# A block-triangular inversion on 64x64 products: both token halves in one piece

## The chip, the cores and the metric

One core of one Trainium2 chip runs the whole kernel. The metric is the device time of one execution in microseconds (us), the median of several runs. Engines: PE is TensorE, DVE VectorE, ACT ScalarE, POOL GpSimd, SP SyncE. PE's clock is granted at one of two levels, 1.2 or 2.4 GHz; the profile gives the mean grant of a stretch as a share of the full one.

## The reference, cut to what matters

The model is one layer of a decoder: an input projection, sliding-window attention and an RWKV-7 recurrence side by side, a merge, and a mixture of 32 experts. The change lies in the recurrence, for 8 heads of dimension 64:

```python
def step(S, inp):
    r_t, w_t, k_t, v_t, a_t, b_t = inp
    sa = jnp.einsum('bhij,bhj->bhi', S, a_t)
    S = S * w_t[:, :, None, :] + sa[..., None] * b_t[:, :, None, :] + v_t[..., None] * k_t[:, :, None, :]
    return S, jnp.einsum('bhij,bhj->bhi', S, r_t)
```

The kernel takes 128 tokens at a time. Within such a block the terms `sa` depend on each other through a strictly triangular matrix per head, so the kernel needs the inverse of (identity minus that matrix), for 8 heads, for each of the two halves of 64 tokens.

## The kernel before, in words

The program runs its stages one after another: norm and transposes, the projection, the mixer (`mix`), the merge, the router, the experts, the combination. All data is float32. `mix` handles nine blocks of 128 tokens: block 0 by itself (`first`), blocks 1 to 7 in a hardware loop, block 8 by itself (`last_block`, without preparation of a next block). Each engine has its own instruction stream, in program order, and the streams meet at semaphores; `s["tup"]`, `s["x1"]`, `s["x1c"]`, `s["yy"]` and `s["tinit"]` are those of the inversion. No planner orders the work: the order is the one written in each engine's `body`.

The inverse is built by doubling. `Tm` holds the inverse of the diagonal blocks of size 2, 4, 8, 16, 32 in turn (`LEVELS`), `TT` its transpose, and `TF` receives the final transposed inverse. A tile has the 128 token rows on the partitions: rows 0 to 63 are the first half of the tokens, rows 64 to 127 the second, and 8 heads (4 pairs of 2) times 64 columns beside each other. The halves are inverted independently. Five levels per block (`PASSES`; three in block 0), each with these steps:

- X1 (L1044): the product of the triangular matrix with `Tm`, 64x64 by 64x64, 8 heads and 2 halves, into banks 3 and 4 (one per half);
- the transposes of `Tm` (L1048), from level 1 on, into banks 7 and 2;
- ACT copies X1 (L649) and the transposes (L652) to memory;
- yy (L1059): the product of the two copies, into banks 5 and 6;
- DVE's masked copy (`copy_predicated`) of the off-diagonal part of yy into `Tm` (L838), or at the last level into `TF` (L842).

Before the change every one of these steps is issued once for each half g, 8 products at a time, and each has its own semaphore count: the second half's X1 and transposes stand on PE between the first half's X1 and the first half's yy. The generator `quarters(*halves)` gives the order of the products. `rb` names the rows of the half and `re` those of e xor its place among the halves; so with one half the row group stays and the other alternates, and with both halves consecutive products have different row and column groups.

Between the levels each engine's stream holds other work that uses the waits. PE: the low-rank products of the next block (L955) behind level 0, the products for W (L1072, L1074) behind level 1, the transposes of W (L1081) behind level 2, the key sums (L962) behind level 3; inside level 4 the final turns (L1036), 16 products that transpose `Tm` into bank 1. DVE: behind level 0's initial updates (L821, L824) the reduction of the attention logits (L828 and three small operations to L831) ahead of the first update; behind update 1 the decays of the next block (L750 to L755), behind update 2 the keys (L763, L765), behind update 3, and ahead of update 4, the key norm (L770, L772), which waits for the key sums. ACT: tanh of the low-rank products (L609, L612) behind level 0, eight exponentials of the logits (L663) and the copy of W (L665) behind level 1, the exponentials of the decays (L617 to L621) and a copy of W (L670) behind level 2, staging of the next block's queries and keys (L593 to L597) behind level 3, the copy of the final turns into `TF` (L634) at level 4. Behind the update of `TF` come the three products with W and U (L1093), the outputs, and the attention's second part. `final_turned`, `final_turns` and `small` are local functions of the engines' streams.

The helper `products(m)`, `marks(m, l, g, kind)` and `updates(m)` turn block and level into semaphore counts. DMA in this stage is a bias table per block and zeros written to scratch by SP (L552 to L556); POOL resets `Tm` and `TT` (L918) and computes a bonus term.

## Time and profile before

| | us |
|---|---|
| median of 3 runs | 1760.02 |
| lowest and highest | 1758.44, 1768.93 |
| the profiled execution, its own time | 1764.77 |
| its span in the trace | 1762.8 |
| mean granted clock over the span | 0.92 |

The times of single instructions come from the profiled execution. A timeline row gives start and length in us, engine, line, operation, output and inputs by the program's names, shapes and the number of instructions merged into the row; in brackets the idle time of the engine before it and what released it. PE records are MATMUL (PE) and weight load (PEld); a float32 product is two records of each. `X_m` is X1 and `T_m`, `TT_m`, `TF_m` are the tiles named above. The ends of matmuls are modelled, and a few records are missing from a trace.

### The profile page before, as it was taken

To read this page: it belongs to the slowest core of one execution; us is meant where nothing else is said; L and a number is where in the kernel's file an instruction comes from. 1 tells how busy PE (TensorE), PEld (TensorE's weight loads), DVE (VectorE), ACT (ScalarE), POOL (GpSimd) and SP (SyncE) were. 2 spreads that over 40 slices of the span, in tenths; PEclk is the share of its full clock that TensorE was granted. 3 is DMA by queue.
4 is the path that set the end of the run, shared out by engine and by line. 5 is a ranking of instruction groups with operands and counts; after the bars stand their busy time and mean duration, and the time that the engine had idled before them with its cause. 6 is when DMAs were issued, how large, how long until landed. Compare 5 with 4: busy or idle time off the path is not lost. (4 is left out here: it accounts for less than half of the span.)

```text
span 1762.8 us, 29839 instructions
## 1 busy us (share of the span) xinstructions
PE 1534.3 (87%) x11358; PEld 1166.5 (66%) x11358; DVE 668.8 (38%) x1386; ACT 560.2 (32%) x1217; POOL 71.6 (4%) x94
## 2 busy tenths in 40 slices
PE   2899999999768888888888879979948999999966
PEld 2899999999657676676676667835534544455422
DVE  3433232111157466565655626414342111111116
ACT  6211111111144465465465452013311111111104
POOL 0000000000001100100110100000010000000011
PEclk9899999999877798888888889989968999999988
DMA  3311111222105045135236205523339999999955
GB/s 122 67 48 39 45 54 59 95 91 88 67 1 123 10 115 123 39 86 123 52 73 158 61 23 168 192 66 148 150 133 416 369 367 365 367 364 373 362 221 236
DMA packets 230948, 267.01 MB, mean 151 GB/s; under 512 B 147504, under 2 KB 193328, under 8 KB 217536
## 3 DMA queue, kind: packets, MB, share of 16 engines
q1 hardware_dynamic: 226240, 248.73, 42.8%
q0 software_dynamic: 4608, 16.78, 2.4%
q8 instruction: 83, 1.36, 0.3%
q14 instruction: 17, 0.14, 0.0%
HBM read 185.79 MB, written 79.69 MB: 151 GB/s over the span
## 5 line engine op out<-in xcount | busy, mean ns | idle before, releaser
L346 PE MATMUL proj_ps<-xh,wh 128*128 128x348 f32 x864 | 279.8, 324 | 7.9 <-DVE wl L395 7.9
L346 PE MATMUL proj_ps<-xh,wl 128*128 128x348 f32 x864 | 279.3, 323 | 0.0
L346 PE MATMUL proj_ps<-xl,wh 128*128 128x348 f32 x864 | 278.9, 323 | 0.0
L1719 PE MATMUL hh_ps<-w_gu,xT 128*128 128x512 f32 x512 | 228.4, 600 | 3.1 <-DMA w_gu<-in_e_up 3.1
L1719 PEld LDWEIGHTS hh_ps<-w_gu,xT 128*128 128x128 f32 x512 | 96.5, 193 | 112.5 <-issue 108.9
L346 PEld LDWEIGHTS proj_ps<-xh,wh 128*128 128x128 f32 x864 | 163.4, 189 | 8.2 <-DVE wl L395 8.2
L346 PEld LDWEIGHTS proj_ps<-xl,wh 128*128 128x128 f32 x864 | 163.7, 189 | 0.0
L346 PEld LDWEIGHTS proj_ps<-xh,wl 128*128 128x128 f32 x864 | 163.5, 189 | 0.0
L395 DVE TENSOR_TENSOR wl<-w_in_sb,wh 128x1024 fp32r<-128x1024 f32 x36 | 44.1, 1226 | 298.7 <-ACT wh L357 298.7
L1517 PE MATMUL h_ps<-wout,ms 128*128 128x512 f32 x256 | 114.4, 602 | 9.9 <-DMA aside<-in_c_aside 9.9
L1736 PE MATMUL y_ps<-w_dn,hT 128*128 128x512 f32 x256 | 115.3, 593 | 1.2 <-DVE y L1860 1.2
L1517 PEld LDWEIGHTS h_ps<-wout,ms 128*128 128x128 f32 x256 | 48.3, 193 | 65.7 <-issue 55.4
L1850 DVE SCALAR_TENSOR_TENSOR sg_e<-sg_e,hh_ps 128x256 f32<-128x256 f32 x32 | 13.5, 421 | 195.4 <-ACT sg_e L1781 195.4
L1044 PE MATMUL mix_ps<-T_m,mats 64*64 64x64 f32 x1376 | 62.2, 241 | 26.7 <-DVE T_m L838 16.7
L363 ACT ACTIVATE raw<-proj_ps 128x1044 f32<-128x1044 f32 x20 | 20.9, 1044 | 194.8 <-PE proj_ps L346 194.8
L1781 ACT ACTIVATE sg_e<-hh_ps 128x256 f32<-128x256 f32 x32 | 12.3, 384 | 214.1 <-PE hh_ps L1719 214.1
L1860 DVE COPY y<-y_ps 128x512 f32<-128x512 f32 x64 | 41.3, 686 | 98.0 <-PE y_ps L1736 98.0
L1736 PEld LDWEIGHTS y_ps<-w_dn,hT 128*128 128x128 f32 x256 | 46.4, 191 | 47.7 <-issue 47.7
L1044 PEld LDWEIGHTS mix_ps<-T_m,mats 64*64 64x64 f32 x1376 | 51.5, 150 | 35.2 <-issue 32.4
L368 ACT ACTIVATE raw<-proj_ps 128x1044 f32<-128x1044 f32 x16 | 16.7, 1044 | 141.9 <-PE proj_ps L346 141.9
L838 DVE COPY_PREDICATED T_m<-lev,mix_ps 64x512 f32<-64x512 uint8 x70 | 50.8, 725 | 28.0 <-PE mix_ps L1059 24.0
L1246 PE MATMUL mrg_ps<-ah,wh_m 128*128 128x512 f32 x128 | 50.6, 395 | 9.6 <-DVE al L1279 9.6
(315 smaller groups left out, 2416.2 us busy)
## 6 DMA issues: line engine op xcount, KB each, us to landing
w_gu<-in_e_gate SPq DMA_DIRECT2D x32, 1024.0 KB, 6.9
w_gu<-in_e_up SPq DMA_DIRECT2D x32, 1024.0 KB, 9.5
w_dn<-in_e_down SPq DMA_DIRECT2D x32, 1024.0 KB, 12.2
x_slots<-cT SPq DMA_DIRECT2D x48, 512.0 KB, 7.0
w_in_sb<-in_w_in SPq DMA_DIRECT2D x36, 512.0 KB, 3.9
xr<-x_slots SPq DMA_DIRECT2D x32, 512.0 KB, 13.3
y_rows<-y SPq DMA_DIRECT2D x32, 512.0 KB, 12.8
bias<-in_c_bias SPq DMA_DIRECT2D x8, 1088.0 KB, 5.8
```

The costliest lines, as they stand in the source:

```text
L346: last = pe.matmul(ps[:, u, g, 0:GROUP], a[:, u, k], b[:, k, cols], start=(k == 0 and a is wh and b is xh), stop=(k == KD - 1 and b is xl))
L363: act.activation(raw[:, u, 1:1 + TG].rearrange("p (g j) -> p g j", g=NGROUPS), ps[:, u, :, 0:GROUP], ACT.Copy).then_inc(ev, 1)
L368: act.activation(raw[:, u, 1:1 + TG].rearrange("p (g j) -> p g j", g=NGROUPS), ps[:, u, :, 0:GROUP], ACT.Tanh, scale=0.5).then_inc(ev, 1)
L395: v.tensor_tensor(wl[:, u], w[:, u], wh[:, u].bitcast(F32), ALU.subtract).then_inc(wl_done, 1)
L838: v.copy_predicated(Tm[half(g)], mask4(l, half(g)), split_ps(half(g))).then_inc(s["tup"], 1)
L1044: last = pe.matmul(bank[3 + b][re, of_pair(pr)], mats[rb, 2 * pr + e, 0, 0, rb], Tm[rb, pr, e], start=True, stop=True)
L1246: last = pe.matmul(ps[:, b], x[:, j % 2, k], y[:, k, rows], start=(k == b * K2 and x is wh and y is ah), stop=(k == (b + 1) * K2 - 1 and y ...
L1517: last = pe.matmul(ps_h[u][:, hf * 512:hf * 512 + 512], ms[:, u, k], wout[:, k, hf * 512:hf * 512 + 512], start=(k == 0), stop=(k == KD - 1))
L1719: last = pe.matmul(ps_h[:, u % 2].rearrange("p a f -> p (a f)"), xT[:, u % 2, k], w[:, u, :, k], start=(k == 0), stop=(k == KD - 1))
L1736: last = pe.matmul(ps_y[:, c], hT[:, u % 2, k], wd[:, u, k, c], start=(k == 0), stop=(k == FK - 1))
L1850: v.scalar_tensor_tensor(sg[:, u % 2], sg[:, u % 2], 1.0, ps_h[:, u % 2, 0], ALU.add, ALU.mult).then_inc(own, 1)
L1860: v.tensor_copy(y[:, u % 2, c], ps_y[:, c]).then_inc(ye, 1)
```

## The change

Each step of a level is issued once for both halves: PE issues all 16 products of X1 under one wait, in the order of `quarters(0, 1)`, then four transposes of 128x128 into bank 7, then all 16 products of yy under one wait. ACT makes one copy of X1 out of banks 3 and 4 and one of the transposes. DVE makes one masked copy over 128 partitions. The counts follow; bank 2 is no longer used by the inversion. The first product with `TF` waits for the whole update of `TF` instead of its first half, and a later wait for the second half goes. The sums and products computed are the same.

```diff
         def products(m):
-            return 2 * PASSES_0 + 2 * PASSES * m if not isinstance(m, int) or m >= 0 else 0
-        def marks(m, l, g, kind=0):
-            before = (4 * PASSES_0 - 1) + (4 * PASSES - 1) * m if not isinstance(m, int) or m >= 0 else 0
+            return PASSES_0 + PASSES * m if not isinstance(m, int) or m >= 0 else 0
+        def marks(m, l, kind=0):
+            before = 2 * PASSES_0 + 2 * PASSES * m if not isinstance(m, int) or m >= 0 else 0
...
         def updates(m):
-            return 2 + 2 * PASSES_0 + 2 * PASSES * m if not isinstance(m, int) or m >= 0 else 0
+            return 2 + PASSES_0 + (PASSES + 1) * m if not isinstance(m, int) or m >= 0 else 0
...
                 for l in range(PASSES_0 if first else PASSES):
-                    for g in range(2):
-                        act.wait_ge(s["x1"], marks(m, l, g))
-                        act.activation(X1[:, :, g], bank[3 + g][:, 0:PAIRS * HD].rearrange("p (a c) -> p a c", c=HD), ACT.Copy).then_inc(s["x1c"], 1)
-                        if l > 0:
-                            act.wait_ge(s["x1"], marks(m, l, g, 1))
-                            act.activation(TT[:, :, g], bank[7 if g == 0 else 2][:, 0:PAIRS * HD].rearrange("p (a c) -> p a c", c=HD), ACT.Copy).then_inc(s["x1c"], 1)
+                    act.wait_ge(s["x1"], marks(m, l))
+                    act.activation(X1[:, :, :, :], banks[:, 3:5, 0:PAIRS * HD].rearrange("p b (a c) -> p a b c", c=HD), ACT.Copy).then_inc(s["x1c"], 1)
+                    if l > 0:
+                        act.wait_ge(s["x1"], marks(m, l, 1))
+                        act.activation(TT[:, :, :, :].rearrange("p a b c -> p (a b c)"), bank[7][:, :], ACT.Copy).then_inc(s["x1c"], 1)
...
                 for l in range(1, (PASSES_0 if first else PASSES) + 1):
-                    for g in range(2):
-                        v.wait_ge(s["yy"], products(m) + 2 * (l - 1) + g + 1)
...
-                            v.copy_predicated(Tm[half(g)], mask4(l, half(g)), split_ps(half(g))).then_inc(s["tup"], 1)
...
+                    v.wait_ge(s["yy"], products(m) + l)
...
+                        v.copy_predicated(Tm[:, :, :, :], mask4(l, slice(0, P)), split_ps(slice(0, P))).then_inc(s["tup"], 1)
...
                 for l in range(PASSES_0 if first else PASSES):
-                    for g in range(2):
-                        pe.wait_ge(s["tup"], updates(m) + (1 if l == 0 else 2 + 2 * (l - 1) + g + 1))
-                        apart(pe)
-                        for pr, b, e, rb, re in quarters(g):
-                            last = pe.matmul(bank[3 + b][re, of_pair(pr)], mats[rb, 2 * pr + e, 0, 0, rb], Tm[rb, pr, e], start=True, stop=True)
+                    pe.wait_ge(s["tup"], updates(m) + (1 if l == 0 else 2 + l))
+                    apart(pe)
+                    for pr, b, e, rb, re in quarters(0, 1):
+                        last = pe.matmul(bank[3 + b][re, of_pair(pr)], mats[rb, 2 * pr + e, 0, 0, rb], Tm[rb, pr, e], start=True, stop=True)
+                    last.then_inc(s["x1"], 1)
+                    if l > 0:
+                        for pr in range(PAIRS):
+                            last = pe.transpose(wide_ps(7)[:, pr], Tm[:, pr].rearrange("p e c -> p (e c)"), ident[:, :])
                         last.then_inc(s["x1"], 1)
-                        if l > 0:
-                            for pr in range(PAIRS):
-                                last = pe.transpose(bank[7 if g == 0 else 2][:, of_pair(pr)], Tm[half(g), pr].rearrange("p e c -> p (e c)"), id64[half(g), :])
-                            last.then_inc(s["x1"], 1)
                     if l == PASSES - 1:
                         final_turns()
-                    for g in range(2):
-                        pe.wait_ge(s["x1c"], marks(m, l, g, 1 if l > 0 else 0))
-                        if l == 0:
-                            pe.wait_ge(s["tup"], updates(m) + 2)
-                        apart(pe)
-                        for pr, b, e, rb, re in quarters(g):
-                            x, y = (TT, X1) if l < PASSES - 1 else (X1, TT)
-                            last = pe.matmul(bank[5 + e][rb, of_pair(pr)], x[re, pr, b], y[re, pr, b], start=True, stop=True)
-                        last.then_inc(s["yy"], 1)
+                    if l == 0:
+                        pe.wait_ge(s["tup"], updates(m) + 2)
+                    pe.wait_ge(s["x1c"], marks(m, l, 1 if l > 0 else 0))
+                    apart(pe)
+                    for pr, b, e, rb, re in quarters(0, 1):
+                        x, y = (TT, X1) if l < PASSES - 1 else (X1, TT)
+                        last = pe.matmul(bank[5 + e][rb, of_pair(pr)], x[re, pr, b], y[re, pr, b], start=True, stop=True)
+                    last.then_inc(s["yy"], 1)
...
                 for g in range(2):
-                    pe.wait_ge(*((s["x1c"], marks(-1, 0, 0, 2)) if first else (s["tinit"], 2 * m + 1)))
+                    pe.wait_ge(*((s["x1c"], marks(-1, 0, 2)) if first else (s["tinit"], m + 1)))
...
                 for g in range(2):
                     pe.wait_ge(s["Uc"], 4 * i + g + 1)
-                    if not first:
-                        pe.wait_ge(s["tinit"], 2 * m + 2)
```

## Rows read from the trace of the kernel before

**Rows 1.** Windows by block, L821 to L821: PE, PEld, DVE, ACT, POOL, clock, DMA share, GB/s.

```profile
548.74:619.95 71.21, 60.11 (x773) 50.00 (x773) 39.00 (x82) 36.69 (x93) 4.84 (x7) 0.76 0.33 78
619.95:683.26 63.31, 52.01 (x773) 42.60 (x773) 38.97 (x81) 36.67 (x93) 4.92 (x7) 0.92 0.36 86
683.26:748.13 64.87, 54.33 (x773) 44.75 (x773) 38.98 (x82) 36.96 (x93) 4.91 (x7) 0.87 0.36 85
...
942.72:1003.79 61.07, 53.29 (x773) 44.12 (x773) 38.81 (x81) 35.14 (x90) 4.91 (x7) 0.89 0.62 138
```

**Rows 2.** Windows by level in the block of 683.26, same columns.

```profile
683.26:687.69 4.43, 3.04 (x80) 2.71 (x80) 4.03 (x7) 0.82 (x3) 0.00 (x0) 1.00 1.13 254
687.69:692.56 4.87, 4.01 (x79) 3.77 (x81) 4.67 (x10) 4.87 (x20) 0.00 (x0) 0.79 0.97 217
692.56:697.81 5.25, 5.25 (x92) 4.42 (x90) 3.31 (x10) 5.00 (x18) 0.00 (x0) 0.87 0.97 215
697.81:703.55 5.74, 5.29 (x100) 4.57 (x96) 1.83 (x5) 5.30 (x14) 0.00 (x0) 1.00 0.62 140
703.55:710.81 7.26, 6.40 (x104) 5.96 (x104) 1.44 (x2) 2.57 (x6) 0.00 (x0) 0.54 0.01 2
```

**Rows 3.** Window of L1021's own records in the same block: PE, PEld, clock, DMA share, GB/s.

```profile
681.62:682.08 0.46, 0.46 (x28) 0.46 (x32) 1.00 1.01 322
```

**Rows 4.** Timeline, several stretches: forms like those added, and one handover.

```profile
508.59 1.01 PE L1059 MATMUL mix_ps<-X_m,TT_m 64*64 64x64 f32 x32 [0.24 <-ACT X_m L649]
509.43 1.48 DVE L838 COPY_PREDICATED T_m<-lev,mix_ps 64x512 f32<-64x512 uint8 x2 [1.58 <-PE mix_ps L1059]
...
657.89 1.09 ACT L700 ACTIVATE pT<-mix_ps 128x512 f32<-128x512 f32 x2 [1.65 <-PE mix_ps L1139]
...
683.26 0.72 DVE L821 COPY_PREDICATED T_m<-lev,mix_ps 128x512 f32<-128x512 uint8 x1
...
698.21 0.66 PE L1081 MATMUL mix_ps<-ident,A_m 128*128 128x128 f32 x4
```

**Rows 5.** Timeline of levels 0 and 1 in the block of 683.26.

```profile
684.09 0.87 PEld L1044 LDWEIGHTS mix_ps<-T_m,mats 64*64 64x64 f32 x32 [0.99 <-issue]
...
687.69 1.47 DVE L838 COPY_PREDICATED T_m<-lev,mix_ps 64x512 f32<-64x512 uint8 x2 [0.34 <-DVE st L831]
...
689.57 0.43 ACT L649 ACTIVATE X_m<-mix_ps 128x256 f32<-128x256 f32 x1
...
690.94 0.20 ACT L661 ACTIVATE st<-st 128x8 f32<-128x8 f32 x1
```

**Rows 6.** Timeline of level 3 and the start of level 4, same block.

```profile
698.80 0.68 PE L1044 MATMUL mix_ps<-T_m,mats 64*64 64x64 f32 x16
...
700.80 1.32 PE L1059 MATMUL mix_ps<-X_m,TT_m 64*64 64x64 f32 x32
...
702.05 1.05 PE L962 MATMUL mix_ps<-headones,kp 128*128 128x2 f32 x8
...
703.14 0.17 DVE L770 TENSOR_SCALAR st<-mix_ps 128x8 f32<-128x8 f32 x1 [3.84 <-PE mix_ps L962]
...
703.55 1.47 DVE L838 COPY_PREDICATED T_m<-lev,mix_ps 64x512 f32<-64x512 uint8 x2
...
704.41 1.12 PE L1044 MATMUL mix_ps<-T_m,mats 64*64 64x64 f32 x16 [1.31 <-DVE T_m L838]
```

**Rows 7.** Timeline of level 4, same block, lower clock.

```profile
707.73 1.86 PE L1036 MATMUL mix_ps<-id,T_m 64*64 64x64 f32 x29
...
709.28 0.36 PE L1059 MATMUL mix_ps<-TT_m,X_m 64*64 64x64 f32 x1
...
710.81 1.47 DVE L842 COPY_PREDICATED TF_m<-lev,mix_ps 64x512 f32<-64x512 uint8 x2 [5.79 <-PE mix_ps L1059]
```

**Rows 8.** Timeline of level 4 in the last block, full clock.

```profile
1023.84 0.68 PE L1044 MATMUL mix_ps<-T_m,mats 64*64 64x64 f32 x16 [0.39 <-DVE T_m L838]
...
1027.76 1.47 DVE L842 COPY_PREDICATED TF_m<-lev,mix_ps 64x512 f32<-64x512 uint8 x2 [3.31 <-PE mix_ps L1059]
```

More of the change, by code:

```diff
@@ L490, in products @@
         def products(m):
-            return 2 * PASSES_0 + 2 * PASSES * m if not isinstance(m, int) or m >= 0 else 0
-        def marks(m, l, g, kind=0):
-            before = (4 * PASSES_0 - 1) + (4 * PASSES - 1) * m if not isinstance(m, int) or m >= 0 else 0
+            return PASSES_0 + PASSES * m if not isinstance(m, int) or m >= 0 else 0
+        def marks(m, l, kind=0):
+            before = 2 * PASSES_0 + 2 * PASSES * m if not isinstance(m, int) or m >= 0 else 0
             if kind == 2:
-                return before + 4 * (PASSES_0 if isinstance(m, int) and m < 0 else PASSES) - 1
-            return before + 1 + (g if l == 0 else 2 + 4 * (l - 1) + 2 * g + kind)
+                return before + 2 * (PASSES_0 if isinstance(m, int) and m < 0 else PASSES)
+            return before + 1 + (0 if l == 0 else 1 + 2 * (l - 1) + kind)
         def updates(m):
-            return 2 + 2 * PASSES_0 + 2 * PASSES * m if not isinstance(m, int) or m >= 0 else 0
+            return 2 + PASSES_0 + (PASSES + 1) * m if not isinstance(m, int) or m >= 0 else 0
         def half(b):
@@ L632, in final_turned @@
                 def final_turned():
-                    act.wait_ge(s["x1"], marks(m, 0, 0, 2))
+                    act.wait_ge(s["x1"], marks(m, 0, 2))
                     act.activation(TF[:, :, :].rearrange("p h k -> p (h k)"), bank[1][:, :], ACT.Copy).then_inc(s["x1c"], 1)
@@ L833, in body @@
                 for l in range(1, (PASSES_0 if first else PASSES) + 1):
-                    for g in range(2):
-                        v.wait_ge(s["yy"], products(m) + 2 * (l - 1) + g + 1)
-                        if l < PASSES:
-                            apart(v)
-                            v.copy_predicated(Tm[half(g)], mask4(l, half(g)), split_ps(half(g))).then_inc(s["tup"], 1)
-                        else:
-                            v.wait_ge(s["x1c"], marks(m, 0, 0, 2))
-                            apart(v)
-                            v.copy_predicated(TF[half(g)].rearrange("p (a e) c -> p a e c", e=2), mask4(len(LEVELS) + 1, half(g)), split_ps(half(g))).then_inc(s["tinit"], 1)
+                    v.wait_ge(s["yy"], products(m) + l)
+                    if l < PASSES:
+                        apart(v)
+                        v.copy_predicated(Tm[:, :, :, :], mask4(l, slice(0, P)), split_ps(slice(0, P))).then_inc(s["tup"], 1)
+                    else:
+                        v.wait_ge(s["x1c"], marks(m, 0, 2))
+                        apart(v)
+                        v.copy_predicated(TF[:, :, :].rearrange("p (a e) c -> p a e c", e=2), mask4(len(LEVELS) + 1, slice(0, P)), split_ps(slice(0, P))).then_inc(s["tinit"], 1)
                     if l == 1 and prep:
@@ L1031, in final_turns @@
                 def final_turns():
-                    pe.wait_ge(s["tup"], updates(m) + (2 * PASSES_0 if first else 2 * (PASSES - 1)) + 2)
+                    pe.wait_ge(s["tup"], updates(m) + 2 + (PASSES_0 if first else PASSES - 1))
                     pe.wait_ge(s["Wc"], 2 * i + 2)
```

## The prediction

> **What bounds the kernel now.** I read the page, then the windows by block, the windows by level inside one block, and the timeline of that block. On the page TensorE (PE) is by far the busiest engine, but that is a mean over stages. The change touches only the mixer, 506.5 to about 1035 us: nine blocks of 128 tokens. The seven blocks of the loop take 64.9 us on average: from the start of the first (548.74) to that of the last block (1003.79) are 455.05 us. Their first three are shown [rows 1]: 71.2, 63.3 and 64.9 us with the same instructions, PE busy 54.33 of the last one's 64.87; what differs is the granted clock, 0.76, 0.92 and 0.87. So the clock is worth up to 7.9 us a block here, more than most edits.
>
> Inside the block of 683.26 I cut at the DVE updates that end each level [rows 2]. PE is busy 3.04 of 4.43 us in level 0, 4.01 of 4.87 in level 1, all 5.25 in level 2, 5.29 of 5.74 in level 3, 6.40 of 7.26 in level 4. The last runs at clock 0.54, so nearly all at the lower level, 1.2 GHz. These five are 27.55 us of 64.87; the other 37.3 us hold nothing that the diff changes. The question is what ends each level.
>
> **Prices of the new forms.** Eight 64x64 products are 16 records. In the present order they use two of the four quadrants of the array at a time: 16 records take 0.68 us, and two groups of yy take their place on PE for 1.25 us (700.80 to 702.05), 0.62 each [rows 6]. In the new order (all eight pairs, b and f alternating) consecutive products lie in different rows and columns, and all four quadrants are in use. L1021 has just that order: its 32 weight loads start within 0.46 us, 14 ns apart [rows 3], and the products end after 0.69 us. I therefore take 0.69 us for a whole product and a slot of 0.62 us (0.46, and 0.16 between groups: 0.62 less 16 records at 0.027 to 0.029, which is what 32 in 0.87 us of level 0 [rows 5] and the old groups give). Transposes: 4 of 128x128 take 0.66 us (L1081) [rows 4]; the slot of the two old groups of 4 is twice 0.38 (2.00 less 1.24, below). ACT: two 128x512 copies take 1.09 us (L700): 0.60 for one, the second starting 0.50 after the first. The two-bank copy is not in the trace; it moves as many elements, so I take 0.60; below it can't be, above I allow 0.76, two of the 0.38 us copies. DVE: a masked copy of 128 partitions takes 0.72 us (L821), of 64 partitions 0.74 (1.47 for two): the number of partitions is free, and half the update is saved, but only the half that PE didn't wait for. From the last record of yy to DVE it is 0.16 us (508.59 and 0.68 to 509.43), from DVE to PE 0.13 to 0.14 (703.55 and 0.73 to 704.41), from PE to ACT 0.05 and from ACT to PE 0.12 (neighbouring rows of the timeline) [rows 4, 6].
>
> The Trainium skill ("TensorE: Matmul & The Clock Gate", section "Wait — 56ns, not 53.3ns?") says that matmuls never start closer than about 25 ns however small they are. By it a product of 32 records would need 0.80 us, not 0.46. The trace disagrees (14 ns), so the measurement decides.
>
> **The bare chain does not shorten.** Before, from a level's first product: both products and both transposes issue in 2.00 us, the first half of yy needs 0.68, then 0.16 to the DVE, 0.73 for the first half's update and 0.14 to PE: 3.71 us. After: product slot 0.62, transposes 0.66 (ACT copies X1 beside them), 0.05 to ACT, 0.60 for TT, 0.12 to PE, yy 0.69, 0.16, 0.72, 0.14: 3.76 us. A gain comes only where PE's own issue or another engine's queue is what ends last.
>
> *Level 0* ends in DVE's reduction of the logits and its three small followers: DVE is busy 4.03 of 4.43 us, and the update at 687.69 is released by DVE itself, not by PE [rows 2, 5]. Gain 0.
>
> *Level 1.* DVE is busy 4.67 of 4.87 us, ACT 4.87. Shorter copies help both: ACT's four copies from 689.57 to the next work at 690.94 (1.37 us) become two (1.00): 0.37 us. DVE's update is 0.74 us shorter, and the decays behind it come earlier by a part of that, as they also wait for ACT's tanh. PE issues yy at 690.79 (689.57+0.50+0.60+0.12; it now waits for TT) instead of 690.56 (687.69+0.73+0.14+2.00), but in half the time, so the W products behind it start 0.2 to 0.35 us earlier.
>
> *Level 2.* The X1 copy waits behind eight exponentials and the W copy on ACT, all moved 0.37 us; from there the bare chain is 0.05 longer, and 0.12 us go that L1081 held the next product back (698.80, for 697.81+0.73+0.14). The next first product comes 0.37-0.05+0.12 = 0.44 us earlier, bounds 0.1 and 0.6.
>
> *Level 3* is bound by PE: after yy it issues the key sums (L962), whose result DVE awaits before it makes the update [rows 6]. First product to L962 is 3.25 us now. After: 0.62+0.66+0.05+0.60+0.12 = 2.05 to yy, and 0.62 behind it: 2.67. Gain 0.58, bounds 0.2 and 0.75. Together the update that opens level 4 comes 1.02 us earlier.
>
> *Level 4* is PE end to end: products, transposes, the 32 turns of L1036, yy, 6.40 us from first product to the masked update of TF (704.41 to 710.81) at the lower clock [rows 6, 7]. 16 records take 1.12 us there for 0.68, factor 1.65. After: product slot 1.0, transposes 0.8, turns 1.55 (707.73 to 709.28, unchanged), yy 1.14, to DVE 0.16: 4.65. Gain 1.75. At the full clock the last block shows 3.92 [rows 8]; after 0.62, 0.50, 1.07 for the turns (32 records at 0.028, and 0.17), 0.69 and 0.16 = 3.04: gain 0.88. These are the two ends; the loop's blocks are nearer the first.
>
> *Behind the update* of TF the first product waits only for the first half today, 0.73 us; after for the whole, 0.72. The second wait, dropped, was never last. The new semaphore counts, the freed bank 2 and the order of the waits at level 0 cost nothing: the TT initialisation is done 0.5 us before. What follows is a chain on PE, ACT and DVE of unchanged length, so it keeps the gain; no DMA or POOL work comes last in it.
>
> **Sum.** A block of the loop gains 1.02+1.75 = 2.8 us; seven 19.4. The last block, with less work between its levels, 1.0 in levels 1 to 3 (partly at the lower clock) and 0.9 in level 4: 1.9. Block 0, three levels, 0.5. Together 21.8 us. Some clock is likely to come back on top: level 4's records now lie closer together, and the lower clock in front of it followed the wait for the key sums, which moves. I add 2 of the 10 us that the rival below gives: 24 us. The profiled execution is 1764.77 us (span 1762.8); 24 less is 1740.8. It lies 4.75 above the median of 1760.02; taken from that the forecast is **1736.0 us**. Bounds of the terms: 10 us (0.1+0.2+0.9 a block, and 1.5 outside) and 31 us.
>
> **Rivals.**
> A. *PE falls to the lower clock* (slower). The same work in shorter bursts with a wait for a copy in each level: PE's busy share of the levels drops. For it: the lower clock follows stretches with gaps (level 1 at 0.79, level 4 at 0.54), and the first block of the loop ran at 0.76 and took 6.3 us over the third [rows 1]. Against it: levels 2 and 3, as full of small products, hold 0.87 and 1.00, and the total of columns streamed is unchanged. Price: each block so struck loses 6.3 and keeps 2.8, net 3.5; with all seven 1760+25-2 = 1783. It decides from 44% of the blocks on (2.8/6.3).
> The Trainium skill ("TensorE: Matmul & The Clock Gate", "A second HAM failure mode: psum-queue depth-cycling") says that frequent small idles between groups of matmuls make the clock swing, which speaks for this rival; the trace agrees so far that it swings here, at 0.87 mean.
> B. *The new order doesn't overlap four quadrants.* Then product and yy keep 0.87 us of loads each, 0.41 more at full clock, 0.67 at the lower. Level 3 loses 0.82 and keeps 0 with level 2's 0.2; level 4 loses 1.3 and keeps 0.45: 0.65 a block, some 5 us: 1755. For it: level 0 issues 32 records in 0.87 us [rows 5]. Against: that has the old order by halves, and L1021 the new [rows 3].
> C. *The clock recovers in level 4.* Then 7.26 us become 0.86+3.04+0.1 = 4.0 instead of 5.5: 1.5 us more a block, 10 in all, 34 us: 1726. For it: denser work there; the block before (63.3 us) had only part of this stretch at the lower clock.
> D. *Level 3's gain is lost to ACT*, whose exponentials (L618 to L621, L670) already end beside the X1 copy, and to a dearer two-bank copy: level 4 alone stays, 1.3 a block, 11 us: 1749.
>
> **How the numbers follow.** The forecast 0.50, A 0.06, B 0.08, C 0.21, D 0.15. One per cent, 17.6 us, is about what a measurement of this kernel can tell from no change. Faster by over 1% means below 1742.4: nearly all of the forecast's own range (1729 to 1745) and C, 0.46+0.21 and a little of D: 0.69. Slower by over 1% is most of A: 0.05. Between: 0.26. The range reaches from C's far side to D and B: 1721 to 1754, leaving out A and the tails.
>
> **What would show it.** L1044 and L1059 as one group each of 32 records in 0.69 us (B wrong), 128x512 copies at 0.60, one update of 0.72; levels 0 and 1 to within 0.5 us as before; first product to L962 near 2.7 us (D wrong); update to TF update near 5.5 at the lower clock, 4.0 at the full one; 37.3 us behind it unchanged; blocks near 62 us at a clock of 0.85 to 0.90. A clock below 0.80 in most blocks makes the prediction wrong.

## The result, and the profile after

| | before | after |
|---|---|---|
| median of 16 runs each, on one chip | 1763.7 | 1745.98 |
| lowest and highest | 1758.44, 1768.93 | 1738.44, 1759.59 |
| the profiled execution, its own time | 1764.77 | 1750.63 |
| its span, mean granted clock | 1762.8, 0.92 | 1748.8, 0.91 |

The ratio is 0.9922 with a 95% interval of 0.9906 to 0.9938, 0.8% or 14 us faster; the two medians lie 17.7 us apart. The time is inside the stated range, but the gain is between 14 and 18 us of the 24 forecast. In the profiled executions it is 14.0 us: 2.0 ahead of the mixer, where the change does nothing, 0.8 in block 0, and 14.4 in the seven blocks of the loop; the last block and what follows it give 3.1 back.

The windows by level of a loop block after, in the columns of [rows 2] with what lies behind the `TF` update as a sixth row:

```profile
740.65:745.10 4.45, 2.48 (x80) 2.14 (x80) 4.04 (x8) 0.88 (x3) 0.00 (x0) 1.00 1.01 225
745.10:749.24 4.14, 2.40 (x77) 2.07 (x79) 3.86 (x8) 4.14 (x16) 0.00 (x0) 1.00 0.92 207
749.24:754.54 5.30, 3.77 (x99) 3.08 (x95) 2.54 (x9) 5.30 (x19) 0.00 (x0) 1.00 0.91 204
754.54:759.60 5.06, 3.38 (x80) 2.74 (x78) 1.10 (x3) 4.35 (x11) 0.00 (x0) 1.00 0.67 150
759.60:765.70 6.10, 4.93 (x100) 4.33 (x100) 0.73 (x2) 2.28 (x4) 0.00 (x0) 0.50 0.01 3
765.70:803.73 38.03, 33.19 (x329) 26.35 (x329) 22.92 (x50) 18.38 (x37) 4.83 (x7) 0.81 0.12 35
```

Against [rows 2] the inversion went from 27.55 to 25.05 us, and PE is busy far less of levels 0 to 3 (2.48 of 4.45, 2.40 of 4.14, 3.77 of 5.30, 3.38 of 5.06). But level 4 runs wholly at the lower clock, and behind it the clock is 0.81 for 38.03 us where the forecast had 37.3. The timeline of levels 3 and 4 after, answering to [rows 6, 7]:

```profile
755.41 0.69 PE L1041 MATMUL mix_ps<-T_m,mats 64*64 64x64 f32 x32 [0.46 <-DVE T_m L836]
...
756.17 0.60 ACT L648 ACTIVATE X_m<-mix_ps 128x512 f32<-128x512 f32 x1 [0.49 <-PE mix_ps L1041]
756.73 0.60 ACT L651 ACTIVATE TT_m<-mix_ps 128x512 f32<-128x512 f32 x1
...
757.47 0.69 PE L1055 MATMUL mix_ps<-X_m,TT_m 64*64 64x64 f32 x32 [0.78 <-ACT TT_m L651]
...
759.60 0.72 DVE L836 COPY_PREDICATED T_m<-lev,mix_ps 128x512 f32<-128x512 uint8 x1
...
760.47 1.14 PE L1041 MATMUL mix_ps<-T_m,mats 64*64 64x64 f32 x32 [1.32 <-DVE T_m L836]
...
765.70 0.72 DVE L840 COPY_PREDICATED TF_m<-lev,mix_ps 128x512 f32<-128x512 uint8 x1 [5.37 <-PE mix_ps L1055]
```

Every form has its forecast price: a product 0.69, a copy 0.60, an update 0.72 us, where two halves took 1.47. Two waits fall on PE in each level: ahead of X1 for DVE's update, and ahead of yy for ACT's copy. Before, then after; the number behind the second bar is PE's idle time ahead of that line, in us over all nine blocks:

```profile
L1044 PE MATMUL mix_ps<-T_m,mats 64*64 64x64 f32 x1376 | 62.2, 241 | 26.7 <-DVE T_m L838 16.7 <-DVE T_m L821 7.9 <-issue 2.1
...
L1059 PE MATMUL mix_ps<-X_m,TT_m 64*64 64x64 f32 x1120 | 46.3, 242 | 6.1 <-ACT X_m L649 3.0 <-ACT TT_m L652 2.0 <-issue 1.0
```
```profile
L1041 PE MATMUL mix_ps<-T_m,mats 64*64 64x64 f32 x1376 | 32.6, 237 | 32.2 <-DVE T_m L836 22.1 <-DVE T_m L820 7.9 <-issue 2.2
...
L1055 PE MATMUL mix_ps<-X_m,TT_m 64*64 64x64 f32 x1120 | 27.0, 237 | 32.8 <-ACT TT_m L651 25.7 <-ACT X_m L648 7.1
```

The wait for the update was there before and grew from 26.7 to 32.2 us; the wait for the copy is nearly new, 32.8 us for 6.1.

The seven loop blocks as one window, before and then after (columns as in [rows 1]). Twice one less the clock, times the length, is the time at the lower clock: 127 us of 455 before, 150 of 441 after. As the clock is rounded to 0.01, such a figure holds to about 4 us.

```profile
548.74:1003.79 455.05, 383.06 (x5411) 316.07 (x5411) 272.68 (x561) 256.45 (x648) 34.31 (x49) 0.86 0.39 91
```
```profile
546.01:986.66 440.65, 354.39 (x5299) 289.51 (x5299) 246.98 (x527) 245.94 (x585) 33.80 (x49) 0.83 0.40 93
```

A place that the diff does not touch changed too: the turn of the loop, where PE goes from L1174 (L1168 after) to the next block's logits. PE's timeline there, before and after:

```profile
860.44 0.66 PE L1174 MATMUL mix_ps<-ident,th 128*128 128x128 f32 x4
865.42 2.18 PE L982 MATMUL mix_ps<-kb,qs 64*128 64x272 f32 x8 [4.33 <-issue]
```
```profile
852.70 1.19 PE L980 MATMUL mix_ps<-kb,qs 64*128 64x272 f32 x8 [1.81 <-issue]
853.82 0.33 PE L988 MATMUL mix_ps<-ident,rv 128*128 128x128 f32 x1
855.38 0.90 PE L988 MATMUL mix_ps<-ident,rv 128*128 128x128 f32 x3 [1.24 <-issue]
```

"issue" means that no semaphore held the engine. The idle time is 4.25 to 4.69 us at each of the six turns before. After, it is 1.8 to 2.2 us and then up to 1.7 us more at five turns, and none at the sixth. A good part of the 14 us is this. The experiments follow both threads: the thinner PE stream with its clock, and the turn.

### The profile page after: what moved, and what is told of

Its sections match the earlier page's. It is cut to its first block and busy times, and to the rows that moved or that the text cites. A ratio compares the mean times of both kernels' runs of the same rounds, so it can differ in the third digit from the quotient of the medians.

```text
span 1748.8 us, 29136 instructions
## 1 busy us (share of the span) xinstructions
PE 1500.1 (86%) x11222; PEld 1132.6 (65%) x11222; DVE 637.3 (36%) x1343; ACT 548.1 (31%) x1140; POOL 71.1 (4%) x94
## 5 line engine op out<-in xcount | busy, mean ns | idle before, releaser
L1041 PE MATMUL mix_ps<-T_m,mats 64*64 64x64 f32 x1376 | 32.6, 237 | 32.2 <-DVE T_m L836 22.1
L1055 PE MATMUL mix_ps<-X_m,TT_m 64*64 64x64 f32 x1120 | 27.0, 237 | 32.8 <-ACT TT_m L651 25.7
L1041 PEld LDWEIGHTS mix_ps<-T_m,mats 64*64 64x64 f32 x1376 | 27.3, 146 | 38.3 <-issue 38.1
```

Of the source, the lines that this page charges most:

```text
L1041: last = pe.matmul(bank[3 + b][re, of_pair(pr)], mats[rb, 2 * pr + e, 0, 0, rb], Tm[rb, pr, e], start=True, stop=True)
L1055: last = pe.matmul(bank[5 + e][rb, of_pair(pr)], x[re, pr, b], y[re, pr, b], start=True, stop=True)
```

## The experiments

"Shift n" is one edit, n instructions that only raise a semaphore nobody awaits, at the start of PE's stream in the first stage, some 500 us ahead of the mixer:

```diff
+            for _ in range(100):
+                pe.sem_inc(t["tick"], 1)
```

"Fill" issues products of constants into bank 2, which holds nothing awaited at those points; their results are not read. As e1 has it:

```diff
+                def fill(n):
+                    for _ in range(n):
+                        pe.matmul(bank[2][:, 0:P], ident[:, :], headones[:, :], start=True, stop=True)
...
+                    if 0 < l < PASSES - 1:
+                        fill(2)
                     if l == 0:
                         pe.wait_ge(s["tup"], updates(m) + 2)
                     pe.wait_ge(s["x1c"], marks(m, l, 1 if l > 0 else 0))
...
                     if l == 3 and prep:
                         key_sums(i + 1)
+                    fill(3 if l == PASSES - 1 else 2)
```

All ratios are to the kernel before, run on the same chip; its medians there were 1760 to 1764 us, so a difference between two runs of different chips holds to some 3 us. "Loop" is the length of the seven blocks in the profiled execution, "lower" its time at the lower clock by the window's clock, "turn" PE's idle time ahead of a block's first products that ends in "issue", at six turns. Where it is 0, PE still waits 1.75 us at each turn, for DVE, ahead of the second group of products.

| run | time | ratio, 95% interval | loop | lower | turn |
|---|---|---|---|---|---|
| before | 1763.7 | | 455.0 | 127 | 4.3 to 4.7 |
| after | 1745.98 | 0.9922 [0.9906, 0.9938] | 440.7 | 150 | 1.8 to 2.2, and up to 1.7; one none |
| e1 after, all fills | 1702.99 | 0.9672 [0.9646, 0.9698] | 395.4 | 24 | 0 |
| e2 after, fill behind the last yy | 1731.57 | 0.9825 [0.9798, 0.9852] | 429.8 | 103 | 1.6 to 2.7, and up to 1.9; one none |
| e3 after, old order of products | 1763.5 | 1.0008 [0.9984, 1.0031] | 449.4 | 126 | 1.6 to 2.2, and 0.9 to 1.3; two none |
| e4 after, 52 increments in level 0 | 1789.33 | 1.0159 [1.0128, 1.019] | 468.2 | 159 | 0 |
| e5 before, fills | 1739.96 | 0.9871 [0.9842, 0.99] | 428.5 | 69 | 0 |
| e6 before, shift 100 | 1726.58 | 0.9796 [0.976, 0.9832] | 417.0 | 58 | 0 |
| e7 after, shift 100 | 1738.33 | 0.9863 [0.9832, 0.9894] | 426.8 | 120 | 0 |
| e8 after, `TF` update in halves | 1749.64 | 0.9922 [0.9893, 0.995] | 442.2 | 150 | 1.6 to 2.2, and up to 1.6; one none |
| e9 before, shift 100, one update | 1754.62 | 0.9961 [0.9941, 0.9982] | 445.8 | 134 | 0 |
| e10 after, all fills, shift 100 | 1705.34 | 0.9675 [0.9659, 0.9691] | 398.1 | 32 | 0 |
| e11 before, shift 50 | 1736.11 | 0.9836 [0.9814, 0.9858] | 426.8 | 85 | 0 |
| e12 after, shift 50 | 1741.32 | 0.9881 [0.9864, 0.9897] | 427.3 | 128 | 0 |
| e13 before, shift 200 | 1762.95 | 1.0015 [0.9985, 1.0045] | 437.8 | 114 | 1.7 to 2.1; one none |
| e14 after, shift 200 | 1749.62 | 0.9932 [0.9906, 0.9958] | 426.8 | 120 | 0 |
| e15 after, shift 100, halves again | 1746.7 | 0.9914 [0.9886, 0.9941] | 436.1 | 96 | 0 |
| e16 before, shift 256 | 1774.9 | 1.0081 [1.0053, 1.011] | 446.9 | 107 | 3.8 to 4.7 |
| e17 after, shift 100, fill ahead of yy | 1719.3 | 0.9754 [0.9733, 0.9775] | 413.3 | 83 | 0 |
| e18 after, shift 100, fill behind yy | 1715.41 | 0.973 [0.971, 0.9749] | 408.4 | 65 | 0 |

**e1 and e2: is it the clock?** e1 fills ahead of yy's wait in levels 1 to 3, and behind each yy; e2 only behind the last:

```diff
+                    fill(3 if l == PASSES - 1 else 0)
```

> The changed kernel with small 128x128 products of two constants put into PE's waits of the inversion (2 behind the transposes, 2 behind yy, 3 behind the last yy; their results go to the free bank 2 and are not read). Clock theory (the levels got shorter as forecast, but PE now waits more, the lower clock is granted for longer behind the update of TF, 99 us in the loop for 58 before, and that takes back about 10 us): the lower clock falls from 150 us of the loop to under 100, and the time goes below the changed kernel's by 5 to 15 us (ratio to the kernel before 0.983 to 0.989). Rival (the part behind TF is longer for a reason of its own, such as the wait for the whole of TF): no gain, or a loss of 1 to 5 us by fillers that end late; ratio 0.992 to 0.995.

> The changed kernel with fillers only behind the last yy of each block (3 products, in the wait for the update of TF). Clock theory: if that one wait decides the clock behind it, most of the gain of the kernel with fillers everywhere comes (3 to 10 us under the changed kernel, ratio 0.985 to 0.990). If the whole thinner inversion decides it, nothing: 0.991 to 0.993. Rival (part behind TF longer by itself): nothing.

With more work on PE the kernel is 43 us faster, far more than the 5 to 15 expected. The windows of levels 3 and 4 and of what lies behind them, in a block of e1:

```profile
731.34:736.41 5.07, 4.72 (x92) 4.18 (x90) 1.10 (x4) 4.35 (x11) 0.00 (x0) 1.00 0.75 168
736.41:740.43 4.02, 3.26 (x104) 2.88 (x104) 0.72 (x2) 1.89 (x4) 0.00 (x0) 1.00 0.00 0
740.43:774.89 34.46, 31.32 (x334) 24.99 (x333) 22.83 (x49) 18.53 (x37) 4.92 (x7) 0.90 0.18 50
```

Level 4 at the full clock takes 4.02 us, rival C's 4.0. But e1 has no idle time at the turn either, so its 43 us are not the clock alone. e2, whose turn is as in the kernel after, gives 14 us for the three products of one place, also more than the 3 to 10 expected.

**e3 and e4: the order, and the opposite of a fill.** e3 issues the 16 products of X1 and of yy by halves; e4 adds time without products behind level 0.

```diff
+                by_half = [*quarters(0), *quarters(1)]
...
-                    for pr, b, e, rb, re in quarters(0, 1):
+                    for pr, b, e, rb, re in by_half:
```
```diff
                         if prep:
                             low_rank(i + 1)
+                        for _ in range(52):
+                            apart(pe)
```

> The changed kernel with X1 and yy issued in the old order, first half's eight products and then the second's, still under one wait and one count: prices the overlap of four quadrants. Forecast's prices: product and yy 0.41 us more each at the full clock, 0.67 at the lower: levels 3 and 4 2.1 us a block longer, levels 1 and 2 half hidden, so 15 to 20 us over the changed kernel, ratio 1.000 to 1.004. Rival (PE's issue was no bound, the time is ACT's and DVE's): 0 to 5 us, ratio 0.992 to 0.995. A third outcome, less than 10 us though each product is 0.4 us longer, would say that PE's higher busy share gives clock back.

> The changed kernel with 52 semaphore increments put into PE's stream behind level 0's low-rank products, where PE waits over 1 us anyway: about the number of PE instructions that the change took out of the loop. PE's idle time at the loop's turn (before L982 4.3 to 4.7 us, in the changed kernel 1.8 and another 1.3 at L988, once none). Theory that the shorter stream shortens the turn: the gap comes back to over 4 us in one piece, blocks 1 to 2 us longer, total 6 to 14 us over the changed kernel (ratio 0.996 to 1.000). Rival (the gap depends on where in time the turn falls, not on the stream's length): gap and time as in the changed kernel, ratio 0.992.

The order over all four quadrants is worth 15 us by the ratios and 17.5 by the medians, about the whole difference between before and after, as e3's expectation had it: without it rival B would have come true. e4's increments took 0.13 us each; the loop grew by 28 us, less than their 47, and its idle time at the turn was gone. Both ranges of its expectation missed (it is 43 us above the kernel after), and neither theory had foreseen that the turn becomes free.

**e5 to e7: which of it is the place of the code?** e5 is the kernel before with `fill(2)` behind yy of levels 0 to 3 and `fill(3)` behind level 4's, e6 and e7 are the two kernels with shift 100.

> The kernel before with fillers behind yy of each level (2 products of constants, 3 behind the last), into bank 2 when its copy is done. It has no wait ahead of yy to fill. Clock theory: the kernel before gains less from fillers than the changed one (its half copies keep PE busier), 10 to 30 us, ratio 0.983 to 0.994; against the changed kernel with fillers (0.967) the change then is worth 25 us or more, so the change's work gain of 18 to 25 us was there and the clock hid part of it. Rival (fillers do something else for the changed kernel, such as another fetch of PE's stream at the loop's turn, and the change itself is worth only 14 us): this kernel reaches 0.975 or less.

> The kernel before with 100 semaphore increments at the very start of PE's stream, where PE waits for the first load; the loop is unchanged, only its place in the stream shifts. PE's idle time at the loop's turn is 4.3 to 4.7 us here, 1.8 and 1.3 in the changed kernel, none in the kernel with fillers. Placement theory: the gap changes (by over 1 us a block) without any change in the loop, and with it the time, by up to 3 us a block, 20 us (ratio 0.985 to 1.005). Length theory: the gap stays at 4.3 to 4.7 and the ratio at 0.998 to 1.002.

> The changed kernel with the same 100 increments at the start. Placement theory: its gaps of 1.8 and 1.3 us become one of over 4 us, or none; time 1750 to 1765 or 1730 to 1740. Length theory: unchanged, ratio about 0.992.

e6 decides. A hundred increments that cost nothing where they stand (the loop starts at 548.76 us, before at 548.74) make the kernel before 35 us faster. Two windows of its levels 3 and 4 and what lies behind, and its loop:

```profile
863.61:869.26 5.65, 5.21 (x98) 4.49 (x93) 1.83 (x4) 5.21 (x14) 0.00 (x0) 1.00 0.66 148
869.26:875.45 6.19, 5.33 (x104) 4.86 (x104) 1.44 (x2) 2.55 (x7) 0.00 (x0) 0.72 0.00 0
875.45:907.75 32.30, 27.87 (x331) 21.82 (x329) 23.46 (x51) 18.45 (x37) 4.93 (x7) 1.00 0.14 39
```
```profile
548.76:965.78 417.02, 358.47 (x5411) 297.55 (x5411) 271.26 (x561) 254.31 (x648) 34.41 (x49) 0.93 0.41 97
```

Behind the `TF` update 32.30 us at the full clock stand for 37.16 in the block of 748.13 before, 4.3 of which are idle time at the turn. In e7, the kernel after at the same shift, the blocks behind the first alternate between 62.0 and 60.9 us, and each has 17 to 21 us at the lower clock:

```profile
748.77:754.86 6.09, 4.93 (x100) 4.32 (x100) 0.72 (x2) 2.27 (x4) 0.00 (x0) 0.50 0.00 0
754.86:791.85 36.99, 33.44 (x329) 27.15 (x329) 22.83 (x50) 18.38 (x37) 4.84 (x7) 0.81 0.13 36
```
```profile
548.77:975.59 426.82, 342.71 (x5299) 281.22 (x5299) 245.55 (x527) 244.80 (x585) 34.24 (x49) 0.86 0.40 95
```

So at a place where neither kernel idles at the turn, the change makes it 12 us slower. e5's fills also move the loop, and its turn is free too; its ratio of 0.9871 lies in the range expected, but it is 13 us slower than e6, which has no fills. So what the kernel before gains in e5 is the place; no gain from the fills is seen.

**e8: is it the wait for the whole of `TF`?** 

```diff
-                        v.copy_predicated(TF[:, :, :].rearrange("p (a e) c -> p a e c", e=2), mask4(len(LEVELS) + 1, slice(0, P)), split_ps(slice(0, P))).then_inc(s["tinit"], 1)
+                        for g in range(2):
+                            apart(v)
+                            v.copy_predicated(TF[half(g)].rearrange("p (a e) c -> p a e c", e=2), mask4(len(LEVELS) + 1, half(g)), split_ps(half(g))).then_inc(s["tinit"], 1)
```

> The changed kernel with the update of TF in two halves of 64 rows again, the first product behind it waiting for the first half alone, as before. Forecast's step and clock theory: 0 to 0.2 us a block, ratio 0.990 to 0.994. Rival (the part behind TF got longer because it now waits for all of TF): 3 us and more are won, ratio 0.990 or less, and the stretch from update to L1089 shortens.

It moves nothing, as the prediction had it.

**e11 to e14 and e16: what the turn depends on.** The pages of the profiles gave the clue: the queue that carries instructions has 83 packets before, 74 after, and 29 in e6 and e7. Its row for the time between 620 and 920 us, before and after:

```profile
q8 instruction: 41, 0.67, 0.9%
```
```profile
q8 instruction: 35, 0.57, 0.8%
```

The columns are queue, kind, packets, MB and share. e6 and e7 have no such row there, only six packets in the loop's first block and one in its last. In both kernels and all 18 runs idle time at the turn and packets in the middle of the loop came together. They do so turn by turn as well: the one turn of the kernel after without idle time, at 661 us, lies in the one stretch without packets, 650 to 720 us, and the turns without idle time in e2, e3, e8 and e13 lie in such stretches too. A packet is 16.4 KB (0.67 MB by 41), and 41 in 4.6 turns are nine a turn, spread over the whole block. I read it as PE's loop being loaded anew in each pass; the row does not name the engine. I counted in the built programs (a float32 product is four instructions, a transpose two) that the loop has 1633 instructions before and 1579 after, and starts behind 1481 and 1459. The traces show 1546 of the 1633, 773 matmul and 773 load records a block; the two starts are in no trace.

The Trainium skill ("Runtime: NRT & Kernel Launch", "Instruction fetch mechanics") says that PE holds 128 KiB of instructions, refilled in blocks of 16 KiB or 256 instructions, and that a taken branch whose target lies outside the current window of two pages stalls. The packets' size agrees. The window of two pages does not: e6 and e7 go round loops of more than six such blocks without a packet and without idle time. An estimate from the first two of its figures is that eight blocks are held, and that a loop of 1633 instructions touches seven or eight of them by its start.

The theory, then: touching eight is one too many. No run shows what is held, and the theory has a free number, an unknown 37 to 55 instructions added to the start, which is the range that fits the runs before. The test is what it says of shifts not yet run:

> The kernel before with 50 instead of 100 increments ahead of PE's stream. Theory (the idle time ahead of the loop's first record depends on where the loop's code lies; it brings lower clock behind it): the time lies between 1724 and 1765 and goes with the idle time at the turn: without it about 417 us for seven blocks and 1727 us in all; with 2 us of it about 430 and 1740; with 4.5 us 455 and 1762. Rival (the start of PE's stream in the first stage is what matters, through the delay of 100 increments, not the place): half of the effect, 1744, with the idle time at the turn unchanged at 0 or 4.5.

> The kernel after with 50 increments ahead of PE's stream. After with none shows 1746 (idle at the turn 1.8 and 1.3 us), with 100 of them 1738.3 (none). Theory: between 1735 and 1760, by the idle time at the turn: none gives 1738, 2 us 1746, 4.5 us 1755 to 1760. If the place does not matter for this kernel: 1742 +- 5 without any relation to the idle time.

> The kernel before with 200 increments ahead of PE's stream; 50 and 100 gave no idle time at the loop's turn and 1736.1 and 1726.6 us. Theory (the loop's instructions are loaded anew at each turn when the loop touches one 16 KB piece too many; PE's loop is about 1633 instructions, 6.4 pieces of 256, and touches 7 or 8 by its place; the start lies 201 plus an unknown 37 to 55 into a piece before, so 182 to 200 into one with 200 more, with which it touches 8): the idle time is back, some 40 packets of the instruction queue in five turns, 1745 to 1765 us. Rival (any code ahead of the loop is good, or the increments' delay): no idle time, no packets, 1725 to 1737.

> The kernel after with 200 increments ahead of PE's stream. Its loop is 54 instructions shorter (about 1579) and starts 160 to 178 into a piece with them: it ends inside the seventh piece. Theory of the pieces: no idle time at the turn, no packets, 1736 to 1743 us, although the same 200 bring both back in the kernel before. Rival (200 increments are bad whatever the kernel): idle time of 2 us and more, 1745 to 1755.

> The kernel before with 256 increments ahead of PE's stream, which puts the loop at the same place within a 16 KB piece as with none. Theory of the pieces: as the kernel before itself, idle time of 4.3 to 4.7 us at each turn, about 41 packets in five turns, 1755 to 1768 us. Rival (code ahead of the loop, or the delay): 1725 to 1745 without idle time.

For e13, e14 and e16 the theory's forecasts of idle time and packets came true. Shift 256 restores the state of none, 41 packets and 3.8 to 4.7 us. Shift 200 brings the turn back in the kernel before (41 packets, 1.7 to 2.1 us) and not in the kernel after (29 in all, none between 620 and 920 us). Why 200 idles half as long as 256 the theory does not say. Of the times, e14 and e16 lie 7 us above their ranges. All three hold besides what the increments cost at the start: the mixer's first update comes at 514.3, 515.6 and 522.8 us for 504.4 to 506.8 in the other runs. Without that they are about 1755, 1740 and 1759, inside the ranges.

e11 lies 9 us above what the theory had for a free turn, and above e6. It took a few blocks to reach its steady 58 us (its first two have 66.5 and 65.0); why is open. With e12 at 1741 the change is again the slower one, by 5 us.

Idle time at the turn is not all that the place decides. In e13 the stretch from L1174 to the next block's first update takes 77.0 us over the six turns, for 75.0 in e6: its 1.9 us of idle time stand in place of the wait for DVE. Yet its loop is 21 us longer than e6's, 15 of them in the inversion, with about twice the time at the lower clock. No run shows the cause of that.

**e9 and e15: which part thins PE out.** e9 takes one part, DVE's single update, into e6; PE's stream stays the same to the instruction. e15 undoes it in e7, with products and marks by halves.

```diff
-                    for g in range(2):
-                        v.wait_ge(s["yy"], products(m) + 2 * (l - 1) + g + 1)
...
+                    v.wait_ge(s["yy"], products(m) + 2 * l)
...
+                        v.copy_predicated(Tm[:, :, :, :], mask4(l, slice(0, P)), split_ps(slice(0, P))).then_inc(s["tup"], 2)
```

e15 gives DVE and PE the inverse of this in the kernel after, and each half its own wait:

```diff
+                    for g in range(2):
+                      pe.wait_ge(s["tup"], updates(m) + (1 if l == 0 else 2 + 2 * (l - 1) + g + 1))
+                      apart(pe)
+                      for pr, b, e, rb, re in quarters(g):
```

> The kernel before with 100 increments at the start of PE's stream (1726.6 us, seven loop blocks 417.0 us of which 54.6 at the lower clock) and one part of the change alone: DVE makes one masked update over 128 partitions, for T and for TF, instead of two. PE's stream is instruction for instruction the same, so its place is too. Theory (PE's work becomes thinner, and it is the wait for the whole update that opens holes): PE waits 0 to 0.6 us more for the update in levels 1 to 4, since the first update could run beside the second half of yy; level 3 and level 4 get no shorter, lower clock in the loop grows from 54.6 to 80 to 120 us, time 1735 to 1750. Rival (the merged update is the useful part of the change): 1715 to 1722. Rival (it is neutral, as the longer wait and the saved 0.73 us cancel): 1724 to 1730.

> The kernel after with 100 increments ahead, and one part undone: two masked updates of 64 partitions, and X1 and yy issued by halves with a wait and a mark each; the transposes and the ACT copies stay in one piece. Theory (it is the one update that opens holes on PE and brings the lower clock; alone it cost 28 us): lower clock in the loop falls from 119.5 to 50 to 90 us and the time from 1738.3 to 1720 to 1732. Rival (one update pays once the rest is in one piece too, as yy is short): 1742 to 1750. The loads of the products no longer overlap, which costs 0.4 us a product, up to 2 us a block.

One update alone costs 28 us, more than the 8 to 23 expected. Levels 3 and 4 of its block with the longest level 3:

```profile
751.98:760.18 8.20, 7.76 (x84) 6.73 (x83) 1.10 (x3) 4.43 (x12) 0.00 (x0) 0.50 0.33 75
760.18:767.96 7.78, 6.65 (x104) 6.02 (x104) 0.73 (x2) 3.08 (x6) 0.00 (x0) 0.51 0.00 0
```

Both are at the lower clock, for 5.65 and 6.19 in e6. In five of the seven blocks level 3 took 5.6 us as in e6, and level 4 between 6.5 and 7.8. Yet undoing it in the whole change gives nothing back: e15 is 8 us slower than e7, where 6 to 18 us less were expected. It has less lower clock (96 us for 120) and is 15 us faster behind the `TF` update, but its inversions take 24 us more. e15 also gives up the order over all quadrants, which e3 priced at 15 to 17.5 us, so it does not tell whether one update pays by itself once the products overlap; that stays open.

**e10, e17 and e18: where the holes are.** e10 shifts e1 by 100; e17 and e18 shift e7's kernel with one kind of fill each, the two of e1 ahead of yy or those behind.

> The kernel after with the extra products of the 1703.0 us run and 100 increments at the start of PE's stream. The run with the extra products alone shows no idle time at the turn of the loop and only 27.3 us at the lower clock there. If idle time at the turn and lower clock are all that place decides, nothing is left to gain: 1701 to 1705. If place also costs time elsewhere (another stage, other waits), it moves by over 5 us either way. If place is a lottery for each build, the idle time at the turn can come back: 1715 to 1730.

> The kernel after with 100 increments ahead (1738.3 us, 119.5 us of the loop at the lower clock) and only the extra products ahead of the wait of yy in levels 1 to 3, two each, where PE waits about 1 us for ACT's copy. Theory (the waits for the one copy are what thins PE out): most of what all the extra products gave, 1703 to 1715 us, lower clock 30 to 70 us. Rival (the waits for the one masked update count as much or more): 1720 to 1735. If it takes both: about half, 1718 to 1724.

> The same with only the extra products behind yy, two in levels 0 to 3 and three in level 4, where PE waits for the one masked update. Alone, three behind the last yy gave 14 us at a place with idle time at the turn. Theory (the waits for ACT's copy are the larger part): 1718 to 1732, lower clock 70 to 110 us. Rival (it is the waits for the update): 1703 to 1715.

e10 agrees with e1 to 2 us: in the filled kernel, whose turn is free at both places, the shift decides nothing. (Without fills e6 and e11, both free, still differ by 9 us.) Of the 33 us from e7 to e10, filling the wait for ACT's copy gives 19 (e17, the outcome of "both") and filling the wait for the update 23 (e18, just above the rival's range). Either alone takes most of it, and neither is the one cause.

One pair is like for like: e5 and e18 have the same fills behind yy and a free turn, and differ by the change. With its waits for the update filled the change is worth 25 us (1739.96 to 1715.41), and without fills it cost 12 (e6 to e7).

## Why the prediction was right in its prices and wrong in its sum

- **Prices of the forms, levels 0 and 3, the four quadrants:** right. Level 3 took 5.65 us in e6 and 5.06 after, 0.59 for 0.58. e3 shows what rival B would have cost: more than its price.
- **Levels 1 and 2:** wrong by 0.42 of the 0.44. At the full clock level 1 fell from 4.86 to 4.15 and level 2 rose from 4.61 to 5.30 (e6 and e7): 9.47 and 9.45 us together. ACT was busy from end to end of both levels in both kernels, so ACT was the bound, and what level 1 gave, level 2 took. The two levels in e6, to set against the second and third row of the kernel after:

```profile
854.14:859.00 4.86, 4.00 (x88) 3.65 (x88) 4.66 (x9) 4.86 (x19) 0.00 (x0) 1.00 0.96 215
859.00:863.61 4.61, 4.05 (x85) 3.44 (x83) 3.31 (x9) 4.61 (x19) 0.00 (x0) 1.00 0.96 215
```

- **Level 4:** the term was 1.75, 1.16 came (7.26 to 6.10). From the first product to the `TF` update it is 5.23 us (760.47 to 765.70) for 4.65: at the lower clock the four transposes hold PE for 1.05 us, not 0.8, and yy takes 1.4, not 1.14.
- **The inversion in all** gained 17.8 us in the seven blocks for a forecast of 19.4. The sum is nearly right by luck: blocks 1 to 3 gained 5.4, 1.2 and 0.4 as their clock differed, and between e6 and e7 it is 8.1. Block 0 gained 0.8 for 0.5. The last block's inversion, with a term of 1.9, became 0.7 longer.
- **The failing step** is "What follows is a chain on PE, ACT and DVE of unchanged length, so it keeps the gain", with the clock's 2 us on top. The chain is the same, its clock is not. The loop falls into three parts: the inversions, the six turns (from L1174, or L1168 after, to the next block's first update) and the rest behind the `TF` updates.

| us | inversions | six turns | rest | loop |
|---|---|---|---|---|
| before | 194.6 | 103.2 | 157.2 | 455.0 |
| after | 176.8 | 90.9 | 172.9 | 440.7 |
| e6, before with shift 100 | 186.3 | 75.0 | 155.8 | 417.0 |
| e7, after with shift 100 | 178.2 | 77.8 | 170.8 | 426.8 |
| e10, e7 with all fills | 164.5 | 77.7 | 155.9 | 398.1 |
| e17, e7 with fills ahead of yy | 167.1 | 77.6 | 168.6 | 413.3 |
| e18, e7 with fills behind yy | 169.8 | 81.4 | 157.2 | 408.4 |

The rest was forecast unchanged and became 15 us longer in both pairs, with the same products and copies. The time at the lower clock rose from 127 to 150 us in the loop, and from 58 to 120 between e6 and e7. Fills alone give it back: in e10 and e18 the rest is 156 and 157 us. (e17's fills shorten the inversions instead.) That is rival A's mechanism, which I had given 0.06 as a fall of whole blocks; it came as a smaller loss spread over the loop.
- **What no step held:** the idle time at the turn. It was in the trace of before, 4.3 to 4.7 us at each turn with "issue" as its cause, and I had counted it as fixed. The change shortened code ahead of the loop and in it, and so moved the loop; that this is what shortened the idle time fits the shifts. Some 12 of the 14 us measured come from the turns (103.2 to 90.9 us), and by e6, e7, e11 and e12 the work of the change alone is between 5 and 12 us slower where both are free of it. That comparison holds for those places; a general figure is not to be had from two. So that the time came inside the range is luck in good part: a term that the prediction left out made up for most of the one that it had wrong.
- **Slips in its sums:** the blocks of the loop average 65.0 us, not 64.9. The upper bounds of its terms give 3.1 us a block, 21.7 in seven, from which the 31 us do not follow. Neither changes the forecast.

The Trainium skill ("TensorE: Matmul & The Clock Gate", "A second HAM failure mode: psum-queue depth-cycling") tells of a kernel in which frequent small idles between groups of matmuls made the clock swing. By that rule the change would lose clock. e17 and e18 agree: with waits filled, the time at the lower clock is 37 and 55 us less.

The best version measured is e1, the change with its holes filled: 1702.99 us, 3.3% faster than before and 24 us below the best of the kernel before (e6). The shorter levels are a gain, once the clock is held, as e5 and e18 show.

## What to carry to other kernels

Merging two staggered halves shortens each step but lets PE wait where the halves hid each other; price the wait in clock as well as in time, and see whether harmless products in the holes pay. Idle time with the cause "issue" at a loop's turn, with packets of the instruction queue beside it, is a matter of where the loop's code starts: try a shift before judging any edit in that loop, since 100 idle instructions here were worth more (35 us) than the change (14 to 18). Compare two kernels at places where both are free of it, and at more than one such place, or a change is credited with what its length did.

## What the hardware showed unexpectedly

- The loop of 1633 instructions idled at its turn as built and with a shift of 200 or 256, and not with 50 or 100; the one of 1579 idled as built, and not with 50, 100 or 200. The idle time was 1.6 to 4.7 us. Without it the kernel before had less time at the lower clock (58 us in e6 for 127); how much of that the idle time itself caused no run shows.
- Extra products made the program faster: three a block at one place by 14 us, all of them by 43, the place of the loop included, and by 33 at places with a free turn (e7 to e10).
- An increment on PE costs 0.13 us in the loop (e4), and 100 of them nothing ahead of PE's first data; 200 and 256 delay the mixer by 8 to 9 and 16 us.
